# Selected and sliding attention of a hybrid decoder layer: the scores of two heads as 64-row matmuls, issued as a pair

**Trace summary.** The page is one execution under the profiler, slowest core; times in us unless marked ns, Lnnn a source line. Parts: engine busy times, 40 slices in busy tenths (PEclk is TensorE's granted clock), DMA queues, the critical chain, the costliest instruction groups (busy, mean ns, idle before and its releaser), DMA issues.

```text
span 1464.8 us, 15973 instructions
## 1 busy us (share of the span) xinstructions
PE 1394.8 (95%) x5036; PEld 716.7 (49%) x5036; DVE 484.9 (33%) x1620; ACT 298.9 (20%) x711; POOL 201.8 (14%) x163
## 2 busy tenths in 40 slices
PE   7999999999999999999999999999999999999990
PEld 3444557766444454454444444444444444444440
DVE  3201513566340043753323322232232222322325
ACT  1111234366201041230111111111111111111110
POOL 1000000000000000002222222222222222222223
PEclk9999999999999999999999999999999999999995
DMA  9121026300007100175899999999999999989933
GB/s 324 58 89 58 31 95 224 116 2 1 0 11 285 58 0 22 53 304 197 276 314 305 316 314 312 321 320 309 307 314 316 311 314 308 314 308 308 317 75 129
DMA packets 74309, 294.30 MB, mean 201 GB/s; under 512 B 13632, under 2 KB 20928, under 8 KB 49568
## 3 DMA queue, kind: packets, MB, share of 16 engines
q1 hardware_dynamic: 54944, 251.95, 47.3%
q0 software_dynamic: 19328, 41.87, 11.4%
HBM read 284.18 MB, written 37.03 MB: 219 GB/s over the span
## 4 chain that ended last, share of the span: by engine, by line
PE 86%; DVE 6%; DMA 3%; ACT 2%; issue 2%; SPq 0%; DVEq 0%; POOLq 0%; ACTq 0%
PE proj L1051 29%; PE outp L1032 15%; PE proj L624 12%; PE tran L1024 4%; PE proj L851 4%; PE proj L874 4%; PE proj L918 3%; PE proj L727 2%; PE proj L940 2%; PE proj L737 2%; PE tran L594 2%; DVE nmax L1605 1%; DMA xg<-x_rows,gidx 1%; PE outp L814 1%; PE outp L889 1%
## 5 line engine op out<-in xcount | busy, mean ns | idle before, releaser
L1051 PE MATMUL proj<-wgu,xgT 128*112 128x512 f32 x1024 | 450.1, 592 | 1.5 <-DVE xgT L1820 1.5
L1051 PEld LDWEIGHTS proj<-wgu,xgT 128*112 128x112 f32 x1024 | 177.2, 178 | 227.8 <-issue 226.2
L1032 PE MATMUL outp<-wdown,eactT 128*112 128x512 f32 x520 | 234.0, 592 | 0.8 <-ACT eactT L1377 0.8
L624 PE MATMUL proj<-ring,xT 128*128 128x512 f32 (+1 forms) x448 | 186.5, 572 | 2.2 <-DMA ring<-in_w_in 1.4
L1849 DVE TENSOR_TENSOR eact<-egate,proj 112x256 f32<-112x256 f32 x64 | 27.0, 421 | 344.4 <-ACT egate L1372 344.4
L533 POOL DMA_INDIRECT sum_rows<-ysb,scur x67 | 108.9, 1625 | 220.6 <-DVE ysb L1834 109.6
L1032 PEld LDWEIGHTS outp<-wdown,eactT 128*112 128x112 f32 x520 | 87.9, 179 | 99.6 <-issue 98.6
L624 PEld LDWEIGHTS proj<-ring,xT 128*128 128x128 f32 x448 | 84.4, 192 | 90.3 <-issue 84.9
L527 POOL DMA_INDIRECT xg<-x_rows,gidx x66 | 67.3, 1020 | 409.5 <-DVE snext L1762 401.9
L1834 DVE TENSOR_SCALAR ysb<-outp,wcur 112x512 f32<-112x512 f32 x65 | 48.8, 751 | 173.6 <-PE outp L1032 173.6
L1372 ACT ACTIVATE egate<-proj 112x256 f32<-112x256 f32 x64 | 24.6, 384 | 389.4 <-PE proj L1051 389.4
(11 more groups left out here) (273 smaller groups left out, 1294.3 us busy)
## 6 DMA issues: line engine op xcount, KB each, us to landing
wgu<-in_w_gate SPq DMA_DIRECT2D x64, 1024.0 KB, 9.6
wgu<-in_w_up SPq DMA_DIRECT2D x64, 1024.0 KB, 18.6
wdown<-in_w_down SPq DMA_DIRECT2D x64, 1024.0 KB, 13.0
ring<-in_w_in SPq DMA_DIRECT2D x5, 2048.0 KB, 16.0
ring<-in_w_xkv SPq DMA_DIRECT2D x4, 2048.0 KB, 8.2
ring<-in_w_out SPq DMA_DIRECT2D x2, 2048.0 KB, 13.8
ring<-in_w_xq SPq DMA_DIRECT2D x2, 2048.0 KB, 12.7
ring<-in_w_xo SPq DMA_DIRECT2D x2, 2048.0 KB, 9.9
```

The costliest lines, as they stand in the source:

```text
L624: last = mm(pp[b][:, 0:W_COLS[c]], xT[:, k, t * P:(t + 1) * P], w[:, k, :], start=(k == 0), stop=(k == KD - 1))
L1032: last = mm(yps[n][0:BLK, :], eactT[:, k, :], wdown[b][:, k, n * 512:(n + 1) * 512], start=(k == 0), stop=(k == 1))
L1051: last = mm(hps[0:BLK, :], xgT[:, k, :], gu[b][:, :, k, :], start=(k == 0), stop=(k == KD - 1))
```

**Old kernel.**

| what | value |
|---|---|
| time, median of 3 runs (lowest to highest) | 1468.99 us (1468.11 to 1470.97) |
| span of the profiled execution | 1464.8 us |
| TensorE busy in the span | 1394.8 us, 95% |
| VectorE busy in the span | 484.9 us, 33% |
| ScalarE busy in the span | 298.9 us, 20% |
| in 282 to 374 us (the attention, 92 us): TensorE busy | 83.6 us |
| the same stretch: VectorE busy | 60.7 us |
| the same stretch: ScalarE busy | 59.5 us |
| granted TensorE clock in that stretch | 1.00 |

**Task.**

```python
SEQ = 512; NSA_HEADS = 8; NSA_KV_GROUPS = 2; NSA_HPG = 4; NSA_DIM = 64; SEL_LEN = 64; SEL_TOPK = 16; WIN = 512; Q_BLOCK = 128
# per block of 128 queries, t = their positions
n_top = min(SEL_TOPK, n_sel)                    # n_sel = 8: every block is taken
s_s = jnp.einsum('bqghd,bgqnld->bghqnl', qrb, k_sel) * scale
s_s = jnp.where(kpos <= t, s_s, NEG)            # selected branch
p_s = jax.nn.softmax(s_s.reshape(...), axis=-1)
s_w = jnp.einsum('bqghd,bkgd->bghqk', qrb, k_win) * scale
p_w = jax.nn.softmax(jnp.where(m_w, s_w, NEG), axis=-1)   # sliding branch
o = gb[..., 0:1] * o_c + gb[..., 1:2] * o_s + gb[..., 2:3] * o_w
```

**Patch.** The row slice `rows` picks partitions 0 to 63 for the even head and 64 to 127 for the odd one, in the queries and in the keys. Scores are issued for two tiles at once (the two heads of one pair, branch and block): both score matmuls, into two banks, and then both masks. The call for tile n thus waits until the banks of n and n + 1 are free, and is made for even n alone. All else stays, the zeros in the key copies too.

```diff
         def att_scores(n):
-            _, h, br, q = ATT[n]
-            if n >= 4:
-                pe.wait_ge(exp_ready, n - 3)
-
-            mm(banks[n % 4][:, 0:(q + 1) * P], nqrT[:, h // 2, q * P:(q + 1) * P],
-               kT[br][:, h // HPG, h % 2, 0:(q + 1) * P], start=True, stop=False)
-            mm(banks[n % 4][:, q * P:(q + 1) * P], ident_b[:, :], causal_b[:, :], start=False, stop=True).then_inc(att_scored, 1)
+
+            for i in (n, n + 1):
+                if i >= 4:
+                    pe.wait_ge(exp_ready, i - 3)
+            for i in (n, n + 1):
+                _, h, br, q = ATT[i]
+                rows = slice(ND * (h % 2), ND * (h % 2) + ND)
+                mm(banks[i % 4][:, 0:(q + 1) * P], nqrT[rows, h // 2, q * P:(q + 1) * P],
+                   kT[br][rows, h // HPG, h % 2, 0:(q + 1) * P], start=True, stop=False)
+            for i in (n, n + 1):
+                q = ATT[i][3]
+                mm(banks[i % 4][:, q * P:(q + 1) * P], ident_b[:, :], causal_b[:, :], start=False, stop=True).then_inc(att_scored, 1)
...
         for n in range(len(ATT) + LAG + 1):
-            if n < len(ATT):
+            if n < len(ATT) and n % 2 == 0:
                 att_scores(n)
```

**After the run.** Run time stayed within half a per cent, up by 0.23%.

| what | before | after |
|---|---|---|
| time, median | 1468.28 us | 1471.73 us |
| ratio to before, 95% interval | | 1.0023 (1.0014 to 1.0032), +3.4 us |
| span of the profiled execution | 1464.8 us | 1468.3 us |
| TensorE busy, 282 to 374 us | 83.6 us | 73.8 us |
| VectorE busy, same stretch | 60.7 us | 59.7 us |

Ratios, intervals and mean clocks in this document leave out single slow executions, such as the one of 1519.44 us among the 15 of the changed kernel.

What follows compares the result with a forecast made beforehand. The prediction took a chain of VectorE to set the attention's length, with each group's first score on it: +4.3 us for later first maxima less 0.8 us gave +3.5 us, 1472.5 us, range 1468 to 1477.5 us.

Steps and rivals of the forecast that it cites:

- its main term: Attention: each group delayed 0.43, 0.32, 0.21 or 0.11 us by width, four times each, +4.3 us; less 0.8 us, +3.5 us.
- That VectorE's chain sets the length of the attention, and TensorE's saved time is off it: Attention: VectorE itself needs 1.26 us per maximum at width 512; faster TensorE gains only some 0.05 us in the first step.
- The rival: Wide attention groups: TensorE sets the 1.26 us, heads overlap fully, three steps lose 0.25 us each: 1463 us; faster given 0.15.
- a quarter to a half of 17 us: Attention: the share of score passes (8 x 2.14 us) that TensorE should lose, off the chain.
- That the first score of a group is on the chain: Head of each attention group: first score, 1.06 us, and then its mask precede the maximum, so their delay counts.
- That the second pass of the first head overlaps only the first pass of the second, three passes instead of two, +4.3 us: Paired scores at each group's head: mask behind both heads, three pass lengths instead of two; +4.3 us over all groups.
- That full overlap would cost 0.5 us: Attention: if both heads' score passes overlapped fully, the change would cost +0.5 us; with no overlap +8.6 us, 1477.6 us.
- the 0.8 us taken off for quicker steps: Attention: slightly quicker steps and earlier transposes were to win back 0.8 us of the +4.3 us.

**Why the time came out near the prediction although a step of it failed.**

The kernel became slower by 3.4 us, ratio 1.0023 (1.0014 to 1.0032); the forecast was 1472.5 us, the median 1471.73 us. The number is close by luck: its main term, +4.3 us in the attention less 0.8 us, was wrong; the attention cost 1.4 us, and 1.7 us came from a stage that the forecast did not look at.

**The main cause, outright.** Two terms. The attention stage took 98.9 us instead of 97.5 us in both traces of each kernel (+1.4 us): sixteen times a change from 64-row to 128-row matmuls, 0.11 us each, stands ahead of the maximum that VectorE waits for (1.26 us from the chain's first score to it instead of 1.15 us), less about 0.07 us in each of the four widest groups. The other 1.7 us lie in the untouched routing stage (20.3 us instead of 18.6 us): next to 1.33 us in which TensorE waits for VectorE, the granted clock falls from 1.00 to 0.50, 2.4 to 1.2 GHz, for 3.4 us (659.0 to 662.4 us). With that idle time filled by five matmuls the stretch was gone in the trace and the routing stage back at 18.6 us; the ratio of the changed kernel fell from 1.0023 to 1.0004 (0.9993 to 1.0015), though by the medians of those runs 1.9 us of the loss were left.

**That VectorE's chain sets the length of the attention, and TensorE's saved time is off it: right.** TensorE's busy time in 92 us fell from 83.6 to 73.8 us, and the row maxima of the wide groups still came every 1.25 us (321.75, 323.00, 324.25 us), with their masks done 0.5 us or more ahead. Only the first step, behind a narrower scaling, went from 1.25 to 1.20 us. The rival, that TensorE sets the 1.26 us and 1463 us is to be had, is refuted by those rows. How much TensorE would lose was put too low: a quarter to a half of 17 us, where 17.1 us is half of the score passes and 34.2 us all of them. 9.8 us of busy time went in the 92 us.

**That the first score of a group is on the chain: right, with full weight.** With the two scores issued as a pair but over all 128 rows, the first maximum came 0.85, 0.65, 0.42 or 0.23 us later by width, four groups took 25.92 us instead of 23.77 us, the attention 105.9 us instead of 97.5 us, and the kernel 1476.84 us (+8.8 us, ratio 1.0060, 1.0042 to 1.0078).

**That the second pass of the first head overlaps only the first pass of the second, three passes instead of two, +4.3 us: wrong.** This is the step that failed. The four records of a pair of 512 columns took 1.06 us, as the two of one head did. The first passes of both heads started at 319.22 and 319.23 us and the second passes at 319.76 us both: an f32 matmul over 64 rows and one over the other 64 rows ran at once from end to end, although the program issues the first head's matmul ahead of the second's. The Trainium skill, "TensorEngine Tiling (Array Packing)", section "Key Properties", says that different tiles can run their weight loads and matmuls in parallel; the trace agrees (1.06 us for the pair).

**That full overlap would cost 0.5 us: wrong too, it is 1.4 us.** No working was given for the 0.5 us, and of the 0.8 us taken off for quicker steps some 0.3 us came. The term that was missing is the change of shape between the 64-row scores and the 128-row mask. It shows where nothing else changed: with 64-row scores issued one tile at a time as before, the mask of a group's first score started 1.05 us after it instead of 0.96 us, that of the second 1.05 us instead of 0.86 us, its weights no longer loaded under the score, and the next score 0.50 us after the mask instead of 0.39 us; in the wide groups the maxima came every 1.55 us and waited for TensorE, and the kernel took 1477.87 us, ratio 1.0063 (1.0045 to 1.0081). So 64-row matmuls alone, without the overlap, made the attention 7.8 us longer (four groups 25.72 us instead of 23.77 us), and pairing them earns all but 1.4 us of it back. The order of issue is not the cause: with the pairs issued over 128 rows the step from mask to maximum stayed at 0.09 us, against 0.20 us with the change. The Trainium skill, "TensorEngine Tiling (Array Packing)", section "Key Properties", says that changing the tiling mode drains the engine; the 0.1 to 0.2 us a change here agrees with it. With only the last two tiles of a group paired, the first maximum came as early as before (VectorE's wait 32.0 us against 31.9 us, and 33.8 us with the change), but six waits of the third maximum, 1.2 us together, appeared, the attention took 99.4 us and the kernel 1471.77 us, ratio 1.0024 (1.0015 to 1.0034).

**Nothing was said of later stages: that left out 1.7 us.** The kernel before the change with 24 short matmuls added behind the attention, all else equal, started its output projection 98.9 us after the first score, as the changed kernel does, and took 1471.18 us, ratio 1.0017 (1.0009 to 1.0026), +2.5 us for a shift of 1.4 us; its routing stage too was 20.3 us long at a clock of 0.76 in 657 to 664 us. All six traces in which that stage began later (by 1.0 to 17 us) and its idle time stood open show the stretch at half clock; both traces of the kernel before show none, with the same idle time (1.33 and 1.34 us). The stretch keeps no fixed place in the work: it began between 0.2 us before the numbering of the rows and 1.0 us behind its start. The mean granted clock of the executions says the same: 0.9886 before (22 executions, and 23 more beside the runs with the filling), 0.9874 with the change (14), 0.9876 with the added matmuls (12), 0.9888 with the change and the filling (12); 0.0012 of 1468 us is 1.8 us lost, or 3.5 us at half speed. Only such averages can be compared: that clock also counts the half clock behind the last matmul (0.50 from 1450 to 1465 us in both kernels), whose length varies, and the first trace of the changed kernel, with the stretch, and the second of the kernel before, without it, both have 0.988. So whether the kernel before has the stretch in a few executions stays open. The Trainium skill, "TensorE: Matmul & The Clock Gate", section "What's actually happening", says that the clock's ratio is set by how busy the engine has been recently; that fits a fall behind idle time. Why the kernel before escaped it, at the same idle time a microsecond earlier, no run shows. Between the kernel before and the one with added matmuls only the moment of the idle time differs; no shift of less than a microsecond was tried, so it is not shown that every later start brings the stretch.

**What to carry to other kernels.**

Find the engine that sets the pace inside a group and the one instruction that the next group's chain waits for; taking work from another engine wins nothing, and anything put ahead of that one instruction counts in full, times the number of groups. Halves of the array for two heads do run at once in f32, but each change between 64-row and 128-row matmuls costs 0.1 to 0.2 us, so issue the small ones together and avoid full-height matmuls right behind those that the chain waits for. When a time moves by a few tenths of a per cent, compare the length of every stage, the untouched ones too, with the granted clock beside it: half of this difference was there.

**What the hardware showed that was not expected.**

- Four f32 records of 512 columns (two 64-row matmuls, different banks) took 1.06 us, the time of two, although issued head after head.
- A change from 64-row to 128-row matmuls cost 0.11 us at the first maximum of each group, and 0.19 us inside a group where the score had run in 0.86 us; the next weights were not loaded under the running matmul (weight loads idle 0.76 us instead of 0.24 us).
- 1.33 us of idle time, behind matmuls of few columns, came with 3.4 us at half clock when the stage began 1.0 us or more later, in six traces of six, and with none where it began as before the change, in two of two. Eight records of 512 columns then took 5.08 to 5.38 us instead of 3.68 us.
